# A hybrid decoder layer on eight cores: the order of the stages between the attention and the MLP is changed

## What was changed

The stages between the attention and the MLP are put into another order, and the joins between them are dropped; engines now wait only for the results that they read.

- Gate a's quarter 0 (twelve groups, `ga0`, in row tiles of 384, 384 and 320) moves into head 3: nine groups are dealt over the fill points behind g, three follow the head, with the sample norm's product between them. POOL loads weight tiles ga 0 and wo 0 in head 3, at samples 2 and 10, where it loaded GLU tiles at 3 and 14.
- Then come the output projection and gate a in turn (pe_wo), and only then the convolution. Its buffers move from region R4 to R2, as `mixT` now lives in R4 while it runs.
- In the convolution ScalarE squares row group 0 of each chunk (`sqc`), and TensorE forms that group's sums two chunks later (`stat`); SP copies the 26 old history rows of one sample sequence per chunk, behind the next history load.
- Gate b follows (list `MIX`), with the taps of chunk 15 between its groups and the sums of row groups 1 and 2 each one block late; squares have four buffers, gate b's result one for all 16 channel tiles. The sums of row groups use other banks in turn.
- The pointwise product comes last, four quarters in one go; its first groups wait for the normalised chunks of their row group. Residual rows 4 to 7 are loaded one by one at the end of each quarter. Stores are awaited at the very end of the program, except that ScalarE waits for the new history rows' stores before the first mean.

TensorE at the end of head 3, before: kt, vS with Ktm, and on are operands of the last block's state update, sample updates and transposes, sqS the sample norm's squares, sct the first history rows of the convolution.

The diff, cut to its core:

```diff
 def gate_steps():
-    return [(("g", 3, c, t), kc, TQ[t][1] / 512) for t in (1, 2) for c in range(4) for kc in range(16)]
+    out = [(("g", 3, c, t), kc, TQ[t][1] / 512) for t in (1, 2) for c in range(4) for kc in range(16)]
+    return out + [(("ga0", c, t), kc, TQ[t][1] / 512) for c in range(3) for t in range(3) for kc in range(16)]
...
-    _each = sum(x[2] for x in STEPS[_h]) / ((8.0 if _h < 3 else 6.4) * sum(POINTS))
+    _each = sum(x[2] for x in STEPS[_h]) / (8.0 * sum(POINTS))
...
+GATING = [("gb", q, c, t) for q in range(4) for c in range(4) for t in range(3)]
+MIX = [GATING[0], GATING[1], GATING[2], ("s0", 14), GATING[3], GATING[4], GATING[5], ("taps",), GATING[6], GATING[7],
+       ("s0", 15), GATING[8], GATING[9], ("fin", 0), GATING[10], GATING[11]]
+_n = 12
+_late = []
+for _t in range(3):
+    for _b in range(4):
+        for _i in range(3):
+            MIX.append(GATING[_n])
+            _n += 1
+            if _i == 0:
+                MIX += _late
+                _late = []
+        if _t < 2:
+            MIX += [("sqr", _t + 1, 2 * _b), ("sqr", _t + 1, 2 * _b + 1)]
+            _late = [("st", _t + 1, 2 * _b), ("st", _t + 1, 2 * _b + 1)]
+        MIX += [("ap", _t, 4 * _b + _i) for _i in range(4)]
+    if _t < 2:
+        MIX += _late + [("fin", _t + 1)]
+        _late = []
...
+    mean_bank = (fbank[5], fbank[4], fbank[5])
+    msq_bank = (fbank[6], fbank[7], fbank[6])
...
-    u4 = [at("u4_%d" % i, R4 + i * 12800, (4, 1600), BF16) for i in range(2)]
-    ub = several("ub", R4 + 25600, 2, (1604,), BF16)
-    sg = [at("sg0", R4 + 32064, (512,), F32), at("sg1", R5 + 16384, (512,), F32)]
-    sgS = at("sgS", R4 + 34112, (96,), F32)
+    u4 = [at("u4_%d" % i, R2 + i * 12800, (4, 1600), BF16) for i in range(2)]
+    ub = several("ub", R2 + 25600, 2, (1604,), BF16)
+    sg = [at("sg0", R2 + 32064, (512,), F32), at("sg1", R5 + 16384, (512,), F32)]
+    sgS = at("sgS", R2 + 34112, (96,), F32)
...
-    sgb = at("sgb", R5, (4, NT), BF16)
-    m1 = several("m1_", R5 + 8704, 2, (512,), F32)
+    sgb = at("sgb", R2, (16, NT), BF16)
+    m1 = several("m1_", AC + 18208, 2, (512,), F32)
...
+    for q in range(4):
+        loads.append((("ga", q), [(w_in_v[:, :, C_GA + q * 512:C_GA + (q + 1) * 512], 0, 512)]))
+        loads.append((("wo", q), [(w_o_v[:, :, q * 512:(q + 1) * 512], 0, 512)]))
...
-        square_sum(3)
-        barrier(e, 3)
+        for t in range(3):
+            if t == 2:
+                square_sum(3)
+            for kc in range(16):
+                product(("ga0", 3, t), kc)
...
+    def pe_wo(e):
+        for q in range(4):
+            for kind in ("ga", "wo"):
+                if (kind, q) == ("ga", 0):
+                    continue
+                ws = slot((kind, q))
+                e.wait_ge(*ld_w[slot_of[(kind, q)]].at((kind, q)))
+                rhs = hT if kind == "ga" else oT
+                for c in range(4):
+                    for t, (c0, n) in enumerate(TG):
+                        key = (kind, q, c, t)
+                        if (kind, q, c) == ("wo", 0, 0):
+                            e.wait_ge(*(rdd.at(("onT", 3, 3)), rdd.at(("onT", 3, 7)), oT_ok.at(3))[t])
+                        free(e, key)
+                        group(e, key, pbank[B.of[key]][:, 0:n],
+                              [(ws[:, kc, c * 128:(c + 1) * 128], rhs[:, kc, c0:c0 + n]) for kc in range(16)])
+
+    def stat(e, key, t, ccs, tiles):
+        c0, n = TG[t]
+        if ccs[0] == 0:
+            free(e, ("mean", t))
+            free(e, ("msq", t))
+        for cc in ccs:
+            e.wait_ge(*sq_ok.at((t, cc)))
+            e.matmul(mean_bank[t][:, 0:n], lhsT=onesm_b, rhs=cb[:, cc, c0:c0 + n], start=(cc == 0), stop=(cc == 15))
+            ins = e.matmul(msq_bank[t][:, 0:n], lhsT=onesm_b, rhs=tiles[cc % len(tiles)][:, 0:n], start=(cc == 0), stop=(cc == 15))
+        ins.then_inc(mm.sem, 1)
+
...
+                stat(e, ("s0", cc - 2), 0, (cc - 2,), sqc)
...
-        barrier(e, 5)
...
+                    if (q, c) == (0, 0):
+                        e.wait_ge(*cb_ok.at(("ap", t, 15)))
...
+        projected(("ga0", 3, 0))
         square_os(3)
+        projected(("ga0", 3, 1))
         root_os(3)
-        barrier(e, 3)
+        projected(("ga0", 3, 2))
...
+    def act_wo(e):
+        for q in range(1, 4):
+            if q == 1:
+                e.wait_ge(*s0_st[2].end())
+                e.wait_ge(*s0_st[3].end())
+            for c in range(4):
+                for t, (c0, n) in enumerate(TG):
+                    key = ("ga", q, c, t)
+                    e.wait_ge(*mm.at(key))
+                    e.activation(out=mixT[:, q * 4 + c, c0:c0 + n], in_=pbank[B.of[key]][:, 0:n], func=AF.Sigmoid).then_inc(rda.sem, 1)
+
...
+        e.wait_ge(*rda.at(("conv", cc, 0)))
+        if cc >= 2:
+            e.wait_ge(*mm.at(("s0", cc - 2)))
+        e.activation(out=sqc[cc % 2], in_=cb[:, cc, 0:512], func=AF.Square).then_inc(sq_ok.sem, 1)
...
+                    if cc >= 4:
+                        e.wait_ge(*mm.at(("st", t, j - 2)))
+                    elif t == 2:
+                        e.wait_ge(*mm.at(("st", 1, j + 6)))
+                    if (t, cc) == (1, 0):
+                        e.wait_ge(*rda.at(("conv", 15, 2)))
+                    e.activation(out=sq[cc % 4][:, 0:n], in_=cb[:, cc, c0:c0 + n], func=AF.Square).then_inc(sq_ok.sem, 1)
...
+                else:
+                    e.wait_ge(*mm.at(("s0", 15)))
+                    e.wait_ge(*st_sc.end())
...
+            if q == 0:
+                for i in range(2):
+                    e.wait_ge(*s0_st[i].end())
+                for i in range(2):
+                    e.memset(sct[i], 0.0).then_inc(sct_z.sem, 1)
...
-                elif s == 3:
-                    load(("glu", 0))
-                elif s == 14:
-                    load(("glu", 1))
...
+                elif s == 2:
+                    load(("ga", 0))
+                elif s == 10:
+                    load(("wo", 0))
...
-        e.wait_ge(*st_sgp.end())
-        for i in range(4):
-            e.wait_ge(*s0_st[i].end())
-        barrier(e, 3)
...
+            e.dma_start(out=sc_s[cc, 0:26, :], in_=sc_in[cc, 4:30, :]).then_inc(st_old.sem, 16)
...
-        e.wait_ge(*st_sc.end())
-        barrier(e, 4)
-        barrier(e, 5)
...
-        for tb in (4, 5, 6, 7):
-            rows_in(tb)
+        e.wait_ge(*mm.at(("conv", 15, 2)))
         e.dma_start(out=pair, in_=pair_in).then_inc(ld_pair.sem, 16)
         e.wait_ge(*mm.at(("gb", 3, 3, 2)))
         for tb in (0, 1, 2, 3):
             rows_in(tb)
-        e.wait_ge(*mm.at(("pw", 3, 3, 2)))
+        for q in range(4):
+            e.wait_ge(*m1_ok.at((q, 3, 2)))
+            rows_in(4 + q)
         for dst, part in halves(x_smp, x1p):
             e.dma_start(out=dst, in_=part).then_inc(ld_x1[8].sem, 16)
...
-        e.dma_start(out=sc_s[:, 0:26, :], in_=sc_in[:, 4:30, :]).then_inc(st_old.sem, 16)
...
+        e.wait_ge(*st_sgp.end())
+        for i in range(4):
+            e.wait_ge(*s0_st[i].end())
+        e.wait_ge(*st_sc.end())
         e.wait_ge(*st_old.end())
```

## The program it belongs to

```python
h = rmsnorm(x, g_norm1)
q, k, v, g, a_lr, glu_a, glu_b, gate_a, gate_b = split(h @ w_in)
o, s_gla = gla_chunked(q, k, v, log_a, s_gla)          # 4 heads, gated linear attention
o = rmsnorm(o, g_gla_norm) * silu(g)
y_a = o @ w_o_gla
u = glu_a * sigmoid(glu_b)
c = layernorm(depthwise_conv31(concat(s_conv, u)) + b_dw, g_ln, b_ln)
y_b = silu(c) @ w_pw2
mixed = sigmoid(gate_a) * y_a + sigmoid(gate_b) * y_b
x = x + mixed @ w_out
x = x + square(relu(rmsnorm(x, g_norm2) @ w_ff1)) @ w_ff2
```

## Where the time went without the edit

| | |
|---|---|
| runs of the kernel before | 2891.45, 2902.94 and 3106.01 us, median 2902.94 us |
| profiled execution | 2894.91 us, of it a span of 2893.3 us on the slowest core (1) |
| other cores' spans | 2855.3 to 2890.5 us |
| TensorE (PE) busy | 2649.8 us, 92% of the span |
| VectorE (DVE), ScalarE (ACT), POOL busy | 1079.7, 714.4, 171.7 us |
| chain that ended last | 81% TensorE, 8% DMA, 3% ScalarE, 2% VectorE |

### Its profile

The page is one execution under the profiler, slowest core; times in us unless marked ns, Lnnn a source line. Parts: engine busy times, 40 slices in busy tenths (PEclk is TensorE's granted clock), DMA queues, the critical chain, the costliest instruction groups (busy, mean ns, idle before and its releaser), DMA issues.

```text
span 2893.3 us, 46026 instructions; the slowest of 8 cores (2855.3 to 2893.3 us)
## 1 busy us (share of the span) xinstructions
PE 2649.8 (92%) x17308; PEld 1295.0 (45%) x17308; DVE 1079.7 (37%) x1775; ACT 714.4 (25%) x1325; POOL 171.7 (6%) x183
## 2 busy tenths in 40 slices
PE   4999979898966999968899999988999999999998
PEld 2345544444433555533444444443444444444443
DVE  4443153534442222102311212244463653635535
ACT  4443243534452111134430000040001001010013
POOL 0000111111110000000000000000000000000000
PEclk9999989999977999999999999999999999999999
DMA  8396457576575887623337356475534435354543
GB/s 214 49 182 117 82 127 165 151 157 157 139 195 115 162 144 141 131 60 55 59 59 146 59 83 151 64 118 92 87 60 78 69 65 82 60 87 59 83 64 124
DMA packets 225316, 310.60 MB, mean 107 GB/s; under 512 B 9312, under 2 KB 168800, under 8 KB 220401
## 3 DMA queue, kind: packets, MB, share of 16 engines
q0 software_dynamic: 161712, 163.65, 38.9%
q1 hardware_dynamic: 63391, 144.03, 16.4%
HBM read 399.74 MB, written 48.74 MB: 155 GB/s over the span
## 4 chain that ended last, share of the span: by engine, by line
PE 81%; DMA 8%; ACT 3%; issue 3%; DVE 2%; SPq 1%; another core or an unknown queue 1%; DVEq 0%; ACTq 0%; POOLq 0%
PE bank L827 65%; DMA S0q<-sg_in 2%; PE bank L1143 2%; PE bank L982 2%; PE tbank L1003 2%; PE bank L1003 2%; PE tbank L982 2%; PE bank L1014 1%; PE tbank L1014 1%; PE bank L1245 1%; DMA S0p<-sg_in 1%; DMA p_x<-x_pre 1%; DMA m_x<-x_main 1%; DMA S0z<-sg_in 1%
## 5 line engine op out<-in xcount | busy, mean ns | idle before, releaser
L827 PE MATMUL bank<-hfT,wslot 128*128 128x512 bf16 (+1 forms) x3072 | 475.5, 318 | 21.8 <-DMA wslot<-w_ff 21.8
L827 PE MATMUL bank<-hT,wslot 128*128 128x512 bf16 (+1 forms) x2560 | 469.9, 344 | 3.8 <-SPq L2457 2.9
L827 PE MATMUL bank<-wslot,fT 128*128 128x512 bf16 x1920 | 422.0, 379 | 0.0
L2200 DVE TENSOR_TENSOR x<-bank,x 128x512 f32<-128x512 f32 x480 | 330.3, 691 | 92.7 <-DVE x L2200 57.4
L827 PEld LDWEIGHTS bank<-hfT,wslot 128*128 128x128 bf16 x3072 | 231.0, 98 | 266.9 <-issue 27.0
L827 PEld LDWEIGHTS bank<-hT,wslot 128*128 128x128 bf16 x2560 | 217.9, 99 | 244.2 <-issue 11.5
L827 PEld LDWEIGHTS bank<-wslot,fT 128*128 128x128 bf16 x1920 | 186.9, 98 | 225.9 <-issue 3.3
L1727 ACT ACTIVATE xs<-bank 128x512 f32<-128x512 f32 (+1 forms) x192 | 84.2, 471 | 821.0 <-PE bank L827 820.1
L2188 DVE SCALAR_TENSOR_TENSOR fT<-bank,xs 128x512 bf16<-128x512 f32 (+1 forms) x192 | 97.1, 532 | 396.7 <-ACT xs L1727 396.6
L2310 POOL DMA_DIRECT2D wslot<-w_in x70 | 69.3, 991 | 920.1 <-PE bank L827 414.6
L827 PE MATMUL bank<-oT,wslot 128*128 128x512 bf16 (+1 forms) x768 | 118.9, 317 | 0.4 <-ACT mixT L1644 0.2
(11 more groups left out here) (262 smaller groups left out, 2780.4 us busy)
## 6 DMA issues: line engine op xcount, KB each, us to landing
wslot<-w_ff POOLq DMA_DIRECT2D x31, 2048.0 KB, 17.6
wslot<-w_in POOLq DMA_DIRECT2D x16, 2048.0 KB, 18.4
u<-ub SPq DMA_DIRECT2D x256, 100.0 KB, 6.4
wslot<-w_in POOLq DMA_DIRECT2D x18, 1024.0 KB, 21.3
wslot<-w_in POOLq DMA_DIRECT2D x36, 512.0 KB, 9.8
S0p<-sg_in SPq DMA_DIRECT2D x32, 512.0 KB, 6.0
sg_s<-S0p SPq DMA_DIRECT2D x32, 512.0 KB, 4.3
S0q<-sg_in SPq DMA_DIRECT2D x24, 512.0 KB, 6.1
```

Source lines behind the costliest of these rows:

```text
L827: ins = e.matmul(out, lhsT=l, rhs=r, start=(i == 0), stop=(i == n - 1))
L2200: e.tensor_tensor(out=x1[tb][:, cg * 512:(cg + 1) * 512], in0=pbank[B.of[key]], in1=x1[tb][:, cg * 512:(cg + 1) * 512], op=ALU.add).then_i ...
```

## Measured

Run time went down by 3.6%.

The changed kernel takes 2795.38 us (median of four runs, 2790.94 to 2911.72); the ratio to the kernel before is 0.9642, with a 95% interval of 0.9613 to 0.967. The forecast was 2806 us with a range of 2778 to 2832. The profiled execution took 2794.24 us, of it a span of 2792.6 us on core 1 again, 100.7 us less than before; the other cores took 2770.6 to 2789.0.

A forecast was written before the change was run, and what follows sets the result against it. The prediction took TensorE to bound the kernel, so only its idle time could be gained; +5 - 2.1 + 6.0 - 18.2 - 57.9 - 22 = -89.2 from 2894.9 gave 2806 us, range 2778 to 2832.

The forecast's parts named there:

- signs that it named: Expected in the trace: head 3 under 115 us with TensorE busy over 80, squares waits 8 to 28, no w_ff wait.
- Gate groups in head 3: Head 3: nine gate-a groups fill TensorE's idle time, but at low clock its path beside the state-load chain lengthens; +5 us.
- No join after head 3: Behind head 3: the 10.4 us join becomes three groups (7.3) and the sample norm's product (1.0); -2.1 us.
- Convolution: Convolution: statistics of row group 0 add 14 pairs of matmuls, history copies per chunk cost 0; +6.0 us.
- End of the convolution: After the convolution: six gate-b groups and one statistics pair (15.2 us) cover the 14.1 us wait for last taps; -18.2 us.
- Mixing and pointwise: Mixing and pointwise stage: lockstep square waits go, ScalarE becomes the bound; 532.4 us falls to 474.5, -57.9 us.
- the lower bound that the prediction named: Mixing stage: waits of 8 us, if SiLUs run without waits; the upper bound was 31.7 us.
- The 5 us for lower clock behind the long waits: Mixing stage: 5 us added for TensorE's lower clock behind the two long waits for squares.
- the seven waits listed: Mixing stage: TensorE's waits for squares of 1.2, 2.1, 5.5, 2.3, 1.4, 1.4 and 4.8 us, summed as 18.
- Table loads: ScalarE in the mixing blocks: two table loads per block at 1.28 us each, next function starting 0.01 us behind.
- Rival 2: Mixing: a table change costs more than its load, ScalarE falls further behind; +21, 2827 us; 0.16 together with head 3's fill failing.
- Row loads and the history copy: MLP: with the history copy moved to the convolution, the 21.8 us wait for a weight load goes; -22 us.

The follow-up runs named there:

- the run with the late tile: Changed kernel with squares on VectorE and gate a's weight tile at sample 1, output projection's first tile loaded after the last state load landed: 0.9595, 2776.79 us.

## Review

### Why the prediction was right, and where it was not

The time lay 11 us below the forecast and within its range. Of the signs that it named one missed: TensorE was busy for 77.8 us in head 3 and not for over 80, as the same work takes less busy time at the higher granted clock (0.85 against 0.73 before). By its own steps:

- *Gate groups in head 3*, +5 forecast. The fill does lie in idle time: taking it out moves 22.3 us behind the head, the 22.0 of the forecast's nine groups, and shortens nothing. The 2.4 us that the profiled head grew are within what executions differ by, so the path that the 5 us were for does not show. What the step overlooked is larger than what it weighed: the chain was lengthened by two weight loads, by some 6 us each, and before the change as well, where the step read one pair with 4.5 us. From the chain before:

```profile
811.25 9.39 DMA S0p<-sg_in
...
874.22 11.36 DMA S0z<-sg_in
```

- *No join after head 3*, -2.1 forecast, -0.75 measured. The stretch was 9.65 us, because 1.4 us of fill came behind the last transposes. The step gave 5 us to the norm's root and scaling where nothing covers them; the join put back, which uncovers them, costs 2.5.
- *Convolution*, +6.0 forecast, +3.4 measured. The 28 statistic matmuls are there. What I had not counted: the stage no longer begins with TensorE at low clock out of a join (granted clock 0.55 in its first 3 us before, 1.00 now, about 1.4 us), and its one wait, for `usm`, is 1.0 us instead of 1.4. Some 0.9 us stay open. The copies at 0 were right.
- *End of the convolution*, -18.2 forecast, -18.6 measured; the cover of six groups is what does it (16.3 us without).
- *Mixing and pointwise*, -57.9 forecast, -66.2 measured: the mis-sized term. The mechanism (ScalarE as the bound, the loss showing at the end of row groups) held, and the run with the squares on VectorE shows it. The failing step is TensorE's side of the block, "6.9 + 0.5 + 0.9 = 8.3": a block has four means and four mean squares, eight matmuls at 0.216, so 1.7 instead of 0.9, and it takes 9.1. ScalarE's 10.3 was near (9.9 to 10.2), its small block a little too long (9.0; 1527.50 to 1535.88 is 8.4). With a lag of 1 us per block instead of 2 the waits are 8.0 us and not 18, the lower bound that the prediction named. The 5 us for lower clock behind the long waits were right: the granted clock was 0.76 from 1513 to 1520 and 0.58 from 1553 to 1560, some 4.6 us, and 5.1 us of TensorE's busy time went with the waits. Two small slips in the sum nearly cancel: the seven waits listed add up to 18.7 and not 18, the remaining statistics (14.7 - 6.0) to 8.7 and not 9.1.
- *Table loads* at what the rows show: in the block above each takes 1.28 us and the next function starts 0.01 to 0.02 us behind it. The Trainium skill (ScalarE: Activation LUTs, What ACT_TABLE_LOAD costs) has a drain of about 1.38 us on top of the load; this trace doesn't agree. By the Trainium skill's figure ScalarE's block would be 12.7 us (an estimate) instead of 9.9, against 9.1 on TensorE. Rival 2 falls by the block as measured.
- *Row loads and the history copy*, -22 forecast, -23.3 measured, by the mechanism named: with the copy put back, the wait comes back.

### What to carry to other kernels

When a stage shows a join followed by idle time, look for independent work that can stand there: here six groups moved ahead of the last taps were worth 16 us, and two joins by themselves 4. When work fills another stage's idle time, its operands' loads come along: here a 2 MB weight load beside a chain of small loads made one of them some 6 us longer, and issuing it after the last small load had landed won more than the wait for the late tile cost. Count an engine's block by instructions on both sides of a handshake, since the wait is the difference of the two.

### What the runs showed that I had not expected

A state load of 512 KB mostly takes 4 to 7 us on the chains of all cores and runs, and 9 to 14 us when it starts 1 to 18 us after POOL issued a 2 MB weight load; in the run with the late tile none on the chain takes over 7.0 us.

TensorE's granted clock can also stay down when its waits are over. In the profiled run with two weight loads moved, on core 3, it was 0.50 (1.2 GHz) from 885 to 890 us, behind waits of 3.6 and 4.1 us; from 895 to 970 us it stood at 0.81, between its two levels, with TensorE busy without a gap, and a quarter of one projection took 35.88 us instead of 29.66. Core 2 of the same die did the same; on the other six cores the clock was 1.00 in the row's stretch (901.5 to 972.8). No run here shows why.
